# First stage of a hybrid-attention and expert step: x by tile, forget gate in four column groups, running logs by scans, bias by two transfers

## The edit

x comes in three transfers with a semaphore each, then the first weight chunk; diff keys come before fox keys. The sums of squares of tile 1 are taken on VectorE, and each x tile is turned as soon as it is scaled; ScalarE and VectorE evacuate the turned columns alternately. The forget weights, padded with zeros from 8 to 32 columns, are the stationary side of eight products, two in each of four groups of 32 columns; a product with a stack of small identities adds the four groups. The logs are turned to eight partitions and summed there by scans of VectorE. The fox keys are turned behind the first scores, and ScalarE copies them. The bias vector is built on all 128 partitions by VectorE and GpSimd, ahead of their parts of the norm, and goes out and comes back skewed in two transfers instead of three.

```diff
+            for t in range(2):
+                sp.dma_start(X[:, t, :], A["x_prompt"][0, t * P:(t + 1) * P, :]).then_inc(x_in[t], 16)
+            sp.dma_start(X[0:DEC, 2, :], A["x_sample"][0]).then_inc(x_in[2], 16)
...
+            load_chunk(0)
+            sp.wait_ge(wff_ok, 1)
+            sp.dma_start(wff[:, :, 0:FH], w_in[:, :, OFF_FF:OFF_FF + FH]).then_inc(ff_in, 16)
+            sp.dma_start(LC[:, :, :], A["cache_fox_logf"][0, 0].rearrange("(t p) h -> p t h", p=P)).then_inc(ff_in, 16)
+            load_keys(1)
+            load_chunk(1)
+            load_keys(0)
+            for k in (2, 3):
...
+            link(g.memset(half[:, :], -0.5))
+            g.memset(ones[:, :], 1.0)
+            g.memset(bvec[:, :, 767:768], 0.0)
+            pool.wait_ge(tab_in, 16)
+            ranges, lowest = t5_ranges()
+            b, lo, hi = ranges[0]
+            g.tensor_copy(bvec[:, :, lo - lowest:hi - lowest + 1], tabB[:, b, :].unsqueeze(2).to_broadcast([P, DH, hi - lo + 1])).then_inc(rel_vec, 1)
...
+            for t in range(NT):
+                power(ss[0:ROWS[t], 0, t:t + 1], 1, 1.0 / D, EPS, *((sumsq_1, 1) if t == 1 else (sumsq, t + 1)), rstd_ok)
...
+            pool.wait_ge(rel_out, 16)
+            skew = bass.AP(rscr.tensor, P - 1, [[DH * 768 - 1, P], [768, DH], [1, BW]])
+            g.dma_start(relb, skew).then_inc(rel_in, 16)
...
-            g.dma_start(rscr.rearrange("h p n -> p h n")[:, :, 0:768], rvec.unsqueeze(0).to_broadcast([P, DH, 768])).then_inc(rel_rows, 16)
-            pool.wait_ge(rel_rows, 16)
-            skew = bass.AP(rscr.tensor, P - 1, [[768, P], [769 * P, DH], [1, BW]])
-            g.dma_start(relb, skew).then_inc(rel_in, 16)
...
+            s.dma_start(tabB.rearrange("p b h -> p (b h)"), A["rel_bias_table"].rearrange("b h -> (b h)").rearrange("(a n) -> a n", a=1).to_broadcast([P, NB * DH])).then_inc(tab_in, 16)
...
+            for t in (0, 2):
+                r = ROWS[t]
+                act_e.wait_ge(x_in[t], 16)
+                s.activation(H[0:r, t, :], X[0:r, t, :], ACT.Square, accum_out=ss[0:r, 0, t:t + 1]).then_inc(sumsq, 1 + t // 2)
+            act_e.wait_ge(rel_vec, 2)
+            s.dma_start(rscr[:, :], bvec.rearrange("p h n -> p (h n)")).then_inc(rel_out, 16)
             act_e.wait_ge(gT_sb, 1)
...
+            for j in range(0, DC, 2):
+                c = HT_ORDER[j]
+                act_e.wait_ge(hT_ps, j + 1)
+                s.activation(hT[:, c, :], ps[:, c, 0:NTOK], ACT.Copy, scale=gT[:, c:c + 1]).then_inc(hT_sb, 2)
...
+                s.activation(kT[0][:, m, 0:PAST], ps[:, FOX_KEY_BANKS[m], :], ACT.Copy).then_inc(kf_sb, 1)
+
+            evac_product(0)
+            act_e.wait_ge(ff_ps, 1)
+            s.activation(zgroups, ps[:, 5, 0:NTOK], ACT.Copy).then_inc(groups_sb, 1)
+            act_e.wait_ge(zabs, 1)
+            act_e.wait_ge(consts, 2)
+            link(s.activation(z[:, 2, :], z[:, 1, :], ACT.Exp, scale=-1.0))
+            s.activation(z[:, 3, :], z[:, 2, :], ACT.Ln, bias=ones[:, 0:1]).then_inc(lse, 1)
+            evac_product(1)
             act_e.wait_ge(zabs, 2)
             s.activation(lam[:, 2:4], lam[:, 0:2], ACT.Exp).then_inc(lse, 1)
+            fox_keys(0)
+            fox_keys(1)
...
+                if p == 0:
+                    fox_keys(2)
...
+                    if i == 3:
+                        fox_keys(3)
...
+            def rows_to_T():
+
+                for t in range(NT):
+                    r = ROWS[t]
+                    pe.wait_ge(rows_ok, t + 1)
+                    for c in HT_ORDER:
                         last = T.transpose(ps[:, c, COL[t]:COL[t] + r], H[0:r, t, c * P:(c + 1) * P], ident[0:r, 0:r])
...
+                        if t == NT - 1:
+                            last.then_inc(hT_ps, 1)
+
+            def cached_keys(x, m, bank):
+
+                for t in range(4):
+                    last = T.transpose(ps[:, bank, t * P:(t + 1) * P], kcache[x][:, t, m * P:(m + 1) * P], ident[:, :])
+                last.then_inc(kc_ps, 1)
+
+            def forget_groups():
+
+                pe.wait_ge(ff_in, 32)
+                for cc in range(2):
+                    for j in range(4):
+                        c = 2 * j + cc
+                        last = mm(ps[32 * j:32 * (j + 1), 5, 0:NTOK], wff[:, c, :], hT[:, c, :], cc == 0, cc == 1)
+                last.then_inc(ff_ps, 1)
+
+            def forget_sums():
+
+                pe.wait_ge(groups_sb, 1)
+                pe.wait_ge(wff_ok, 2)
+                for t in range(NT):
+                    r = ROWS[t]
+                    last = mm(ps[0:r, 5, NTOK + t * FH:NTOK + (t + 1) * FH], zgroups[:, COL[t]:COL[t] + r], stack[:, :], True, True)
+                last.then_inc(ff_ps, 1)
+
+            def past_logs_to_rows():
+
+                for i in range(4):
+                    last = T.transpose(ps[0:FH, 6, i * P:(i + 1) * P], LC[:, i, :], ident[:, :])
+                last.then_inc(ct_ps, 1)
...
 
                 pe.wait_ge(lf_ok, 1)
...
-                for i in range(4):
-                    mm(ps[0:FH, 5, i * P:PAST], LC[:, i, :], upto[:, 0:PAST - i * P], i == 0, i == 3)
-                for i in range(4):
...
-                mm(ps[0:DEC, 6, q + 2 * FH:q + 3 * FH], upto[0:DEC, 0:DEC], LF[0:DEC, 2, :], False, True).then_inc(ct_ps, 1)
+                for t in range(NT):
+                    r = ROWS[t]
+                    last = T.transpose(ps[0:FH, 5, COL[t]:COL[t] + r], LF[0:r, t, :], ident[0:r, 0:r])
+                last.then_inc(ct_ps, 1)
+
+            def running_logs_to_queries():
+
+                pe.wait_ge(ct_rows, 1)
+                for t in range(NT):
+                    r = ROWS[t]
+                    last = T.transpose(ps[0:r, 6, t * FH:(t + 1) * FH], CT[:, PAST + COL[t]:PAST + COL[t] + r], ident[0:FH, 0:FH])
+                last.then_inc(ct_ps, 1)
+
+            rows_to_T()
...
+                if i in (3, 4, 5):
+                    pe.wait_ge(kf_sb, i - 1)
+                for j, c in enumerate(HT_ORDER if i == 0 else range(DC)):
+                    if i == 0:
+                        if j % 2 == 0:
+                            pe.wait_ge(hT_sb, j + 2)
+                        else:
+                            pe.wait_ge(hT_odd, j // 2 + 1)
...
-            pe.wait_ge(kc_sb, 8)
-            for i in range(BEFORE):
-                project(i)
-            cumsums()
+            project(0)
+            forget_groups()
+            pe.wait_ge(kc_in[1], 16)
+            for m in range(4):
+                cached_keys(1, m, m)
+            forget_sums()
+            past_logs_to_rows()
+            project(1)
+            new_logs_to_rows()
...
+                if p == 0:
+                    pe.wait_ge(kd_sb, 4)
...
+                if p == 0:
+                    running_logs_to_queries()
+                    pe.wait_ge(kc_in[0], 16)
+                    cached_keys(0, 0, FOX_KEY_BANKS[0])
+                    cached_keys(0, 1, FOX_KEY_BANKS[1])
                 if p == 1:
...
+                if p == 0:
+                    pe.wait_ge(kf_sb, 1)
+                    cached_keys(0, 2, FOX_KEY_BANKS[2])
...
+                    if i == 3:
+                        pe.wait_ge(ct_sb, 1)
+                        cached_keys(0, 3, FOX_KEY_BANKS[3])
...
             V.memset(LF[:, :, :], 0.0)
+            dve.wait_ge(consts, 1)
+            V.tensor_reduce(stack[:, :], ident[:, :].rearrange("p (j n) -> p n j", j=4)[:, 0:FH, :], AXX, ALU.add).then_inc(wff_ok, 1)
+            dve.wait_ge(tab_in, 16)
+            ranges, lowest = t5_ranges()
+            for b, lo, hi in ranges[1:]:
+                ins = V.tensor_copy(bvec[:, :, lo - lowest:hi - lowest + 1], tabB[:, b, :].unsqueeze(2).to_broadcast([P, DH, hi - lo + 1]))
+            ins.then_inc(rel_vec, 1)
+            dve.wait_ge(x_in[1], 16)
+            V.scalar_tensor_tensor(H[:, 1, :], X[:, 1, :], 1.0, X[:, 1, :], ALU.mult, ALU.mult, accum_out=ss[:, 0, 1:2]).then_inc(sumsq_1, 1)
             dve.wait_ge(gT_ps, 1)
-            V.tensor_copy(gT[:, :], ps[:, 7, 0:16]).then_inc(gT_sb, 1)
+            V.tensor_copy(gT[:, :], ps[:, 7, NTOK:NTOK + 16]).then_inc(gT_sb, 1)
             for t in range(NT):
                 scaled_rows(0, t).then_inc(rows_ok, 1)
-            for g8 in range(8):
-                dve.wait_ge(kc_ps, g8 + 1)
-                V.tensor_copy(kT[g8 // 4][:, g8 % 4, 0:PAST], ps[:, g8, :]).then_inc(kc_sb, 1)
-            dve.wait_ge(small_in, 16 * 7)
-
-            dve.wait_ge(ff_ps, 1)
+            dve.wait_ge(gT_sb, 1)
+            for j in range(1, DC, 2):
+                c = HT_ORDER[j]
+                dve.wait_ge(hT_ps, j + 1)
+                V.tensor_scalar(hT[:, c, :], ps[:, c, 0:NTOK], gT[:, c:c + 1], None, ALU.mult).then_inc(hT_odd, 1)
+            for m in range(4):
+                dve.wait_ge(kc_ps, m + 1)
+                V.tensor_copy(kT[1][:, m, 0:PAST], ps[:, m, :]).then_inc(kd_sb, 1)
+            dve.wait_ge(g_in, 16 * 3)
...
```

(136 more changed lines are left out.)

11 lines of the change are left out of this document (5 added, 6 removed).

## What the kernel has to compute

```python
h = _rmsnorm(x, g_mix)
u = h @ w_in                       # fox q,k,v | forget (8 columns) | diff q,k,v
logf = log_sigmoid(u[..., OFF_FF:OFF_DQ] + b_forget)
c_all = cumsum(concatenate([plogf, logf], axis=1), axis=1)
o_f = softmax(fq @ fk.T * scale + c_q - c_k, causal) @ fv
bias = rel_table[_t5_bucket(k_pos[None, :] - q_pos[:, None])]
a = softmax(dq @ dk.T * scale + bias, chunk-causal)       # two maps per head
o_d = _rmsnorm((a[:, :, 0] - lam * a[:, :, 1]) @ dv, subln_g) * (1 - lambda_init)
x = x + concatenate([o_f, o_d]) @ w_o
x = x + _moe(_rmsnorm(x, g_ffn), ...)                     # top 4 of 32 experts
x = x + (p @ w_ple_proj) * sigmoid(_rmsnorm(x, g_ple) @ w_ple_gate)
y = _rmsnorm(x, g_final)
```

## Baseline

| | before |
|---|---|
| time, median of 3 runs (lowest to highest) | 1252.76 us (1251.81 to 1254.34) |
| profiled execution, time | 1252.61 us |
| its span | 1250.8 us |
| TensorE busy, share of the span | 1180.7 us, 94% |
| TensorE busy, 0 to 6.4 us and 6.4 to 13.8 us | 0.00 and 3.71 us |
| the same, 13.8 to 21.4 us | 6.85 us |
| the same, 43.3 to 45.3 us (first scores) | 2.00 us |
| the same, 71.5 to 130 us | 58.50 us |
| DMA moved, mean | 367 GB/s |

### Its profile

One profiled execution on the slowest core, in us unless ns is written; L12 is line 12 of the kernel. 1 busy time (PEld: TensorE's weight loads), 2 busy tenths in 40 slices (PEclk: granted clock), 3 DMA queues, 4 the chain that ended last, 5 costly groups with the idle time before them and its releaser, 6 DMA issues.

```text
span 1250.8 us, 15465 instructions
## 1 busy us (share of the span) xinstructions
PE 1180.7 (94%) x5949; PEld 492.2 (39%) x5949; DVE 309.9 (25%) x893; ACT 179.3 (14%) x419; POOL 76.8 (6%) x143
## 2 busy tenths in 40 slices
PE   6999999999999998899999998889999999988897
PEld 5565666543333333233333333333333333333342
DVE  2343466452111111112111211111121211111253
ACT  3223343111000000001000000000000000000022
POOL 6000022000000000000000000000000000000000
PEclk8999989999999999999999999999999999999999
DMA  9981346959999999999999999999999999999981
GB/s 297 314 244 29 109 138 245 378 207 427 428 426 429 427 427 428 428 427 415 426 428 429 427 429 429 428 429 428 427 429 402 427 428 426 427 427 428 426 333 42
DMA packets 65179, 459.64 MB, mean 367 GB/s; under 512 B 9244, under 2 KB 26236, under 8 KB 40292
## 3 DMA queue, kind: packets, MB, share of 16 engines
q1 hardware_dynamic: 58880, 447.77, 86.7%
q0 software_dynamic: 4048, 10.70, 2.3%
q10 hardware_dynamic: 2196, 0.37, 0.2%
HBM read 444.42 MB, written 19.45 MB: 371 GB/s over the span
## 4 chain that ended last, share of the span: by engine, by line
PE 71%; DMA 25%; ACT 2%; DVE 1%; issue 0%; SPq 0%; POOLq 0%; POOL 0%; DVEq 0%; ACTq 0%
PE ps L924 68%; DMA ring<-in_w_up 16%; DMA ring<-in_w_gate 8%; PE ps L1248 1%; ACT area L821 1%; DMA ring<-running_logs 1%; DMA ring<-in_cache_fox_k 1%; PE ps L936 0%; PE ps L1071 0%; PE ps L945 0%; PE ps L1040 0%; PE ps L1038 0%; PE ps L1152 0%; PE ps L1064 0%; PE ps L1412 0%
## 5 line engine op out<-in xcount | busy, mean ns | idle before, releaser
L924 PE MATMUL ps<-ring,area 128*64 128x512 f32 x3264 | 727.1, 595 | 42.4 <-DMA ring<-in_w_up 32.1
L924 PEld LDWEIGHTS ps<-ring,area 128*64 128x64 f32 x3264 | 228.6, 137 | 491.8 <-issue 412.3
L1744 DVE TENSOR_SCALAR area<-ps 128x512 f32<-128x512 f32 x32 | 22.1, 692 | 351.7 <-PE ps L924 351.7
L924 PE MATMUL ps<-H,area 128*64 128x512 f32 (+1 forms) x408 | 98.5, 600 | 0.0
L924 PE MATMUL ps<-area 128*64 128x1 f32 (+9 forms) x780 | 91.1, 303 | 2.3 <-DVE area L1736 1.0
L635 POOL DMA_INDIRECT expert_rows<-area,rowi x33 | 32.1, 974 | 892.7 <-ACT area L826 892.7
L1750 DVE TENSOR_SCALAR area<-ps 128x512 f32<-128x512 f32 x34 | 23.5, 692 | 222.4 <-PE ps L924 213.3
L924 PE MATMUL ps<-hT,ring 128*128 128x320 f32 x256 | 75.5, 451 | 0.0
L924 PE MATMUL ps<-ring,hT 128*128 128x512 f32 (+2 forms) x224 | 71.8, 536 | 0.5 <-ACT hT L756 0.5
L924 PEld LDWEIGHTS ps<-area 128*64 128x64 f32 (+4 forms) x780 | 41.9, 136 | 70.0 <-issue 67.2
L811 ACT ACTIVATE area<-ps 128x512 f32<-128x512 f32 x34 | 20.3, 597 | 302.9 <-PE ps L924 302.9
(11 more groups left out here) (250 smaller groups left out, 546.6 us busy)
## 6 DMA issues: line engine op xcount, KB each, us to landing
ring<-in_w_gate SPq DMA_DIRECT2D x64, 2048.0 KB, 25.5
ring<-in_w_up SPq DMA_DIRECT2D x64, 2048.0 KB, 26.0
ring<-in_w_down SPq DMA_DIRECT2D x64, 2048.0 KB, 27.2
ring<-in_w_in SPq DMA_DIRECT2D x16, 512.0 KB, 8.5
expert_rows<-ring SPq DMA_DIRECT2D x1, 5120.0 KB, 17.9
ring<-expert_rows SPq DMA_DIRECT2D x10, 512.0 KB, 22.3
ring<-in_w_in SPq DMA_DIRECT2D x2, 2048.0 KB, 10.1
ring<-in_w_o SPq DMA_DIRECT2D x2, 2048.0 KB, 9.7
```

The source lines that it names most:

```text
L924: return T.matmul(out, lhsT, rhs, start=first, stop=last)
L1744: V.tensor_scalar(gate, ps[:, b, :], LIMIT, None, ALU.min).then_inc(g_sb, 1)
```

## Forecast, written ahead of the run

TensorE, in program order, was taken to bound the first part from about the tenth microsecond; terms from a first product at 16 us put the third near 38.0 instead of 45.26, 7.3 us less, rounded up to 1245.0 us, range 1241.0 to 1249.5.

## On the chip

The edit saved 0.8% of the run time.

The changed kernel takes 1243.29 us (median of 4 runs, 1242.03 to 1244.48), the kernel before on the same chip 1253.55 us (4 runs): a ratio of 0.992, 95% interval 0.9902 to 0.9937. That is 10.3 us by the medians. The forecast was 1245.0 us, with 1241.0 to 1249.5 as its range.

The account below looks back on a forecast made before the run.

Parts of the forecast that it names:

- Direction and main cause: Whole kernel: faster at 0.90, 1245.0 us, by taking most of the forget gate and running logs off TensorE's path.
- All that follows moves: After 45.26 us: whatever is taken out ahead on TensorE moves all later work, expert loads included; nothing taken off for later stages.
- The first product at 16 us: Start of TensorE's products: bias vector ahead of the norm puts last x tile's scaling near 14.5, first product at 16.
- The column groups at 2.5 us: Forget gate on TensorE: 48 passes become 16 in four column groups, given 2.5 us in the sum.
- The first two products at 5.6 and 5.0 us: The two products attention waits for: 5.6 and 5.0 us in the sum; before, 11.20 us together at clock 0.79.
- the turning of the running logs to the queries and of the fox keys: Behind the first scores: running-log transposes and fox keys, given 2.5 us as the sum's last term.
- The third product: TensorE after running logs and first scores: to stand near 38.0 us, all fox keys counted, instead of 45.26.
- the 7.3 us forecast for that point: Start of the third product: 7.3 us earlier than the 45.26 us of the kernel before.
- 11 small transposes for the logs: Running logs, 5.20 us on TensorE before: now 11 small transposes, with the sums on VectorE.
- The strongest way to the other side: Late bias table: copies hold all row scales past 27 us, first product at about 30, 1256 us; slower given 0.04.

## Looking back

### Why the forecast held, and which of its terms did not

**Direction and main cause: right.** The forecast was 1245.0 us, from taking most of the forget gate and of the running logs off TensorE, which works almost without a pause through this part; 1243.29 us was measured, against 1253.55 before. The start of attention's first values product is the mark here; nearly all the changed work stands ahead of it. With the forget gate alone put back into the changed kernel, the mark came 3.45 us later; with the running logs alone, 3.75; with both, 8.96 us later, at 53.98 us, just where the kernel before has it (45.02 in the changed kernel), and the kernel took 1251.96 us, a ratio of 0.9982 (0.9968 to 0.9996) to the kernel before. These two parts, and the slow clock in and behind the forget gate's 8-column products, are the main cause of the gain. The other parts of the change (x by tile, fox keys behind the first scores, the early bias vector, the order of loads) together moved the mark by nothing. One of them is needed all the same: with x in one transfer and turned by column, and all else as changed, the mark came at 52.65 us. Whether the two parts alone would bring as much in the kernel before was not run; it is argued from its trace, where TensorE waits only 0.76 us between 13.82 and 53.98 us, so that work taken out there should count nearly in full.

**"All that follows moves": right.** Router and first expert start 8.83 us earlier, with the same lengths of work in between, though the expert stage is fed by weight transfers: its loads wait for TensorE, and two of them moved from 242.57 and 268.13 to 233.74 and 259.30 us, by 8.83 as well.

**The first product at 16 us: wrong by 1.9.** The first product of x with the mixing weights starts at 17.94. The forecast put the scaling of the last x tile "near 14.5 and the first product at 16"; the scaling began at 15.44, and turning and evacuation then took 2.5 us, not 1.5. The 30 copies of the bias vector hold VectorE from 6.91 to 11.37 us, and the squares of tile 1 come only behind them. This term cost less than it seems: with the copies left out, the last tile was scaled 2.42 us earlier, at 13.02, and the first product came 1.25 us earlier, but in the trace TensorE then waited 3.37 us for the second weight chunk, and the time was no better (1244.97 us).

**The column groups at 2.5 us: twice what they took.** The forget gate's products in four groups of 32 columns took 1.22 us for 16 records of 320 columns, where the 16 records of the first product, with the same columns moving, took 4.47: 3.7 times as fast. The Trainium skill, "TensorEngine Tiling (Array Packing)", section "Theoretical Speedup", puts up to 4 times on a dimension of at most 32; the trace agrees, with 3.7.

**The first two products at 5.6 and 5.0 us: too long by 1.7 together.** 5.6 is half of the 11.20 us that the two took in the kernel before, at a clock of 0.79 (27.0 to 38.1 us), so the term carried that slow clock over; 5.0 was given without a working. In the changed kernel it was not there: 4.47 and 4.41 us, clock 1.00. With the 8-column products put back it returned (0.50 from 27 to 30 us), with the logs alone put back it did not; so it goes with the forget gate's products. With them back, the low clock met the turning of the diff keys (3.63 us instead of 1.97) and not the two products (4.54 and 4.47 us), because the change also puts the first product ahead of the forget gate. What the forecast took as a fixed price of the products was a price of the work ahead of them, which the change took away.

**What cancelled.** Start 1.9 us too early, groups 1.3 and products 1.7 us too long, the turning of the running logs to the queries and of the fox keys 2.06 us (0.25, 0.93, 0.44 and 0.44) instead of 2.5. The third product, with the last fox keys counted in (0.88 us), stands at 36.4 us; the forecast said 38.0, and 45.26 was before. So the 7.3 us forecast for that point were about 1.6 short. That the sum came nearer than several of its terms is luck: the late start hid most of what the groups and products saved beyond the forecast. The forecast also counted 11 small transposes for the logs where the trace has 10 (4, 3 and 3); the sum does not use the count.

**The strongest way to the other side did not come.** The forecast's way to a slower kernel was that the bias copies hold the row scales past 27 us. They did delay them, but to 15.44 us for the last tile: without the copies it was 13.02, in the kernel before 12.41, so 2.4 of the 3.0 us go with the copies. What kept the delay cheap is that tiles are turned one by one, while TensorE would wait anyway: with x in one transfer and turned by column the mark came 7.63 us later, at 52.65, and the kernel took 1250.05 us. That run changes the transfer and the order of turning at once, and which of them counts is not shown. Against the kernel before x by tile is no gain, only a price not paid.

### What to carry to other kernels

Where one engine works through a list without a pause, count what leaves that list and what it does to the clock behind it. Feeding the list earlier is worth nothing where the next wait stands close behind: with the bias copies left out the first product started 1.25 us earlier, and TensorE then waited 3.37 us for a weight chunk. Feeding it later can still cost: x whole and turned by column cost 7.63 us. Narrow products are dear twice here: 24 products of 8 columns took 4.7 to 6.4 us, and the clock fell to its lower level in or behind them, while the same sums in four column groups and three small products took under 2. Undo parts singly and together, and read a mark in the trace beside the times: at the mark the forget gate and the logs cost 3.45 and 3.75 us singly and 8.96 together, an excess that the clock explains for the most part, while by the times (about 4.5, 4.0 and 7.8 us, each known to about 3) no excess can be seen.

### What the runs showed of the hardware

The granted clock fell while TensorE was busy without a break: with the 8-column products put back alone it went to 0.50 behind 4.66 us of them, and in the kernel before and with the logs put back too it went to 0.50 while they ran. In the changed kernel and with the logs alone put back it stayed at 1.00 there. It also fell after waits (0.53 in the window behind one of 3.37 us, with the bias copies left out; 0.50 from 21 to 24 us, after one of 1.42 us that ended at 16.97, with x whole and early transposes); that the waits are the cause is not shown.

In these traces TensorE's first run of transposes is slow while the clock's column still shows 1.00: in the kernel before, the first 16 transposes of keys take 421 ns a record and the next 16, 8 us later, 272. The Trainium skill, "TensorE: Matmul & The Clock Gate", Part 1, says that "the default state is throttled, and activity releases the throttle"; these two numbers agree with it. With x whole and turned by column, the turning (7.39 us) and the first product (606 ns a record against 437 in the changed kernel) were slow with the column at 1.00. With 16 transposes put ahead of them the turning took 5.77 us, but the column then fell to 0.50, so early transposes were no sure remedy here.

The issue of a transfer of 16 KB took 6.16 us of its queue in the changed kernel, and 5.91 before. After the cached logs, in runs of 32 bytes, the queue issues nothing until 10.26 us, and the second weight chunk, issued at 11.18, is what TensorE later waits for, by 0.59 us. Whether its own short runs or the transfers ahead of it hold the queue was not tried (timeline, queue of SyncE):

```profile
4.06 6.16 SPq L423 DMA_DIRECT2D LC<-in_cache_fox_logf  x1
10.26 0.87 SPq L418 DMA_DIRECT2D ring<-in_cache_diff_k  x1
11.18 0.59 SPq L411 DMA_DIRECT2D ring<-in_w_in  x1
```
